# Moving the per-head mixer's steps, the query sums and the projection read-outs of a two-layer decoder step

## The chip, the cores and the metric

One NeuronCore of a Trainium2 chip runs the whole program. The metric is the device time of one execution in microseconds (us), taken as the median of several. Below, PE is TensorE's matmul, PEld its weight load, DVE VectorE, ACT ScalarE, POOL GpSimd and SP SyncE; a "q" behind an engine's name is its queue of DMA issues.

## The reference

Two layers of a decoder are computed for 512 prompt positions and 8 sample rows, with the same weights. All is fp32. Cut to what matters here:

```python
def even_layer(x, ...):                 # layer 0: 4 GLA heads and 4 retention heads
    h = rms_norm(x, norm_g) * (1 + scale) + shift
    qa, ka, va, ra, ga, qb, kb, vb, gb = split_cols(h @ w_in, EVEN_SIZES)
    ...                                 # per head: q, k are 512x128, v is 512x256
    o_inter = q * decay @ state
    scores = decay * (q @ k.T)          # within a chunk of 64 (retention: rotary q, k)
    o = o_inter + scores @ v
    state = decay * state + k_dec.T @ v # also for each of the 8 sample rows
    o = rms_norm(o) * silu(gate)
    return x + gate * (o @ w_out)

def odd_layer(x, ...):                  # layer 1: 8 heads
    qc, kc, vc, gc, ud, vd, gd = split_cols(h @ w_in, ODD_SIZES)
    qc, kc = rms_norm(qc, q_norm_g), rms_norm(kc, k_norm_g)
    # stick-breaking attention; the sample rows also read 16 pages of 128 cached keys and values each
    # chunked spatial gate: tril(w_s) @ rms_norm(gelu(vd)) + b_s, times gelu(ud), times silu(gd)
    return x + gate * (mixed @ w_out)
```

## The kernel before

Activations stand as 16 chunks of 128 features by 520 columns (512 positions and 8 sample rows), split into a high and a low part (`act_hi`, `act_lo`). A weight tile is 2048 x 128. It comes in two **units** of 1024 x 128 each: SP loads one into `raw`, ACT copies it to `w_hi` (`hi`), DVE writes the rest to `w_lo` (`lo`), and TensorE runs 48 matmuls per unit (8 chunks, three products, two halves of 260 columns) into one of two PSUM buffers `pt`. After the second unit of a tile some engine reads `pt` out into a buffer `G[n]`; this adds one to the semaphore `evac`. A `mod` unit is two matmuls of 512 columns for the conditioning vector.

Every engine runs the same function `walk` over the units of a **turn** (one head, or a group of tiles), and between units takes one step of a generator, the **mix**: `go_on(mix)` runs it to its next `yield`. The order on each engine is thereby written out by hand, and the engines meet only at semaphores. In layer 0 (`L0_ORDER`, 28 units, 12 of them tile units numbered u2, u3, u8, u9, u12, u13, u16, u17, u22, u23, u26, u27, the rest `mod` units) the mix is `passed(rest0(i - 1), first0(i))`: the steps of `rest0` of the head before come after u2 to u16, and the six steps of `first0`, 0 to 5, after u17, u21, u22, u23, u26 and u27. `first0` transposes v into the token order (semaphore `v_t`, read by ACT into `vtok` and by DVE into `srow0`), makes the decays (GLA) or rotates q and k (retention), multiplies them into q and k (`qk`), makes the scores (`sc`, `sct`) and the first four chunk products (`key_values(i, 0)`). DVE folds these into the running state (`state_steps`, `s_step`), and updates the eight sample rows' states `st` (`st_step`); for this POOL sends `srow0` to DRAM and back to all partitions (`vb_in`). `rest0` does the other four chunks, the sample outputs (`os`), the output (`o`), and its norm and gate (`o_n`, `g_sig`, `mixed`).

The last head's turn has its own mix, `last_passed`, with half steps inside u22, u23, u26 and u27 (`FINE`), into which the first steps of its own `rest0` are put; the rest of them follow in the first turn of `out0`, in which `take` makes `act_hi` and `act_lo` of the mixed values, which TensorE awaits chunk by chunk (`act_ready`).

Layer 1 has two parts. `l1a`: four turns of eight units for q (two turns) and vd (two turns). Its mix has 36 steps: the start of turn j is step 9j, and the step after its unit u is 9j + 1 + u. Squares of a pair of heads are made by ACT at the steps `Q_AT`, summed over features by TensorE at `Q_SUM`. `l1b`: a turn of ten units per head with eleven steps of `mix1` (step 0 at the start, step n after unit n - 1). It holds the attention and the spatial gate of one head, and also the keys and values of one sample row: DVE multiplies 16 cached key pages (`keys`, two pages a block), which POOL loads into two slots as they come free, and TensorE uses the 16 value pages (`value_pages`), which SP loads. In `l1b` ACT reads `pt` out, right after its copy `hi` of a unit, and DVE does not (`evac` is None in its `walk`).

Of the kernel before, what the change touches and what calls it, by code (L numbers as in the profile page):

```python
# [65 lines left out]
Q_AT, Q_SUM, V_AT = [4, 8, 13, 17], [5, 10, 14, 19], [22, 26, 31, 35]  # L66
# [57 lines left out]
def build(nc, a, o, cst):  # L124
    ctx = ExitStack()
    with ctx:
# [391 lines left out]
        def last_passed(rest, first, own):  # L518
# [9 lines left out]
            for n in range(3):  # L528
                go_on(own)
                yield  # L530
            yield
# [14 lines left out]
        def _(pe):  # L546
# [143 lines left out]
            def first0(i, gla):  # L690
                pe.wait_ge(s("evac"), i * 6 + (T_L0 + 2))
# [5 lines left out]
                for t in range(NT):  # L697
                    for d in range(2):
                        tr(M[1 + t // 2][:, 256 * (t % 2) + P * d:256 * (t % 2) + P * d + P],
                           G[d][:, P * t:P * t + P])  # L700
# [18 lines left out]
                yield  # L719
                yield  # L720

                pe.wait_ge(s("qk"), i + 1)
                for t in range(NT):
                    tr(M[0][:, P * t:P * t + P], G[3][:, P * t:P * t + P])
                for t in range(NT):
                    last = mm(M[2][:, P * t:P * t + P], G[3][:, P * t:P * t + P], G[2][:, P * t:P * t + P])
# [18 lines left out]
            def rest0(i):  # L745
                key_values(i, 1)
                yield
# [5 lines left out]
                last.then_inc(s("os"), 1)  # L753
                pe.wait_ge(s("s_step"), i * 8 + 8)
# [51 lines left out]
            def l1a_mix():  # L806
                for n in range(L1A_STEPS):
                    for r in range(4):
                        if n == Q_SUM[r]:
# [5 lines left out]
                    if n == Q_SUM[3] + 2:  # L815
# [29 lines left out]
            def mix1(i):  # L845
                first = isinstance(i, int) and i == 0

                yield
                yield
# [4 lines left out]
                if not first:  # L854
                    pick(i)
# [13 lines left out]
                mm(M[1][:, 0:8], ones[:, :], tmp[0][:, T:N])  # L869
                pe.wait_ge(s("vn"), i + 1)  # L870
                tr(M[2][:, 0:P], ws)
# [95 lines left out]
        def _(act):  # L967
# [14 lines left out]
            def walk(name, i, order, mix=None, ahead=(0, 1), fine=(), evac=None, par0=0):  # L982
# [3 lines left out]
                for u in range(2 * len(order)):  # L986
# [4 lines left out]
                    if evac is not None and u % 2:  # L991
                        act.wait_ge(s("pe_tile"), tile_no(name, i, u) + 1)
                        evac(u // 2, pt[(par0 + u // 2) % 2][:, :, 0:HALF]).then_inc(s("evac"), 1)
# [77 lines left out]
            def first0(i, gla):  # L1071
                if gla:
                    f(lah, la[:, :, bass.ds(i * P, P)], ACT.Copy).then_inc(s("lah"), 1)
                act.wait_ge(s("v_t"), i + 1)
                f(vtok[:, 0:2, :], M[1].rearrange("p (t d) -> p t d", t=2), ACT.Copy)
                f(vtok[:, 2:4, :], M[2].rearrange("p (t d) -> p t d", t=2), ACT.Copy).then_inc(s("vtok"), 1)
# [8 lines left out]
                yield  # L1085
                yield
# [105 lines left out]
            def l1a_mix():  # L1192
                for n in range(L1A_STEPS):
                    for r in range(4):
# [3 lines left out]
                        if n == Q_SUM[r]:  # L1198
# [8 lines left out]
                    if n == Q_SUM[3] + 2:  # L1207
# [945 lines left out]
```

## Time and profile before

| | |
|---|---|
| median of 3 runs | 2236.68 us (2233.88 to 2237.07) |
| the profiled execution's own time | 2236.68 us |
| its span, first to last instruction | 2235.1 us |
| busy share: PE, DVE, ACT, POOL | 95%, 52%, 27%, 9% |
| granted TensorE clock, mean | 0.970 |
| layer 0, one head's turn | about 93 to 94 us, 8 of them |
| `l1b`, one head's turn | about 83 to 88 us, 8 of them |

The rows below come from this one execution. A timeline row gives start and duration; overlapping instructions are merged into one row with a count, and in brackets stands the idle time before it and what ended it.

### The profile page before, as it was taken

What the parts mean: (1) busy time and instruction counts of PE and PEld (TensorE: products, weight loads), DVE (VectorE), ACT (ScalarE), POOL (GpSimd) and SP (SyncE); (2) the same over time, 40 slices, a digit from 0 to 9 for tenths busy, and PEclk for the clock granted to TensorE, in tenths of its full rate; (3) what the DMA queues carried; (4) which work ended last, traced back from release to release, by engine and by line L of the source; (5) the groups of instructions that cost most, each with busy time, mean ns of one, the idle gap of its engine ahead of it and who ended that gap; (6) DMA issues with size and microseconds to landing.
All of it is one profiled execution on the core that took longest, in us unless ns stands there. A gap on an engine that the chain in (4) does not pass through costs nothing.

```text
span 2235.1 us, 45304 instructions
## 1 busy us (share of the span) xinstructions
PE 2115.2 (95%) x16847; PEld 1870.3 (84%) x16847; DVE 1156.0 (52%) x3617; ACT 605.0 (27%) x773; POOL 199.7 (9%) x319
## 2 busy tenths in 40 slices
PE   6779999999999999899899988999999999999997
PEld 2258898888988888899789987888888888888997
DVE  1443544435445356543452576776677667635332
ACT  1322122221221212322233323333223323324221
POOL 0000101101011011000000001111101111000110
PEclk8889999999999999999899999999999999999999
DMA  9877666566665766334422466898788788753441
GB/s 319 298 227 243 184 196 197 175 215 193 206 192 184 225 188 189 102 113 116 163 76 86 124 217 219 265 301 271 253 289 278 256 276 272 246 181 104 131 134 57
DMA packets 401524, 444.97 MB, mean 199 GB/s; under 512 B 17268, under 2 KB 307406, under 8 KB 399807
## 3 DMA queue, kind: packets, MB, share of 16 engines
q1 hardware_dynamic: 359270, 311.99, 45.5%
q0 software_dynamic: 32288, 122.12, 16.0%
q10 hardware_dynamic: 9810, 8.73, 1.2%
q8 instruction: 103, 1.69, 0.3%
q14 instruction: 53, 0.43, 0.1%
HBM read 416.18 MB, written 26.61 MB: 198 GB/s over the span
## 4 chain that ended last, share of the span: by engine, by line
PE 80%; DVE 9%; DMA 5%; ACT 3%; issue 3%; SPq 0%; DVEq 0%; POOLq 0%; ACTq 0%
PE pt L548 64%; PE m L548 14%; DVE arena L1733 2%; DMA arena<-in_cache_k 2%; PE m L552 2%; DMA raw<-in_e_w_ada 1%; ACT arena L971 1%; ACT w_hi L971 1%; DVE w_lo L1349 1%; DMA arena<-in_o_k_norm_g 1%; PE pt L552 1%; DVE arena L1896 1%; DVE arena L1468 0%; DVE act_lo L1429 0%; DVE arena L1787 0%
## 5 line engine op out<-in xcount | busy, mean ns | idle before, releaser
L548 PE MATMUL pt<-act_hi,w_hi 128*128 128x260 f32 x4384 | 911.8, 290 | 36.8 <-DVE w_lo L1349 12.3
L548 PE MATMUL pt<-act_hi,w_lo 128*128 128x260 f32 x4384 | 891.7, 285 | 0.0
L548 PE MATMUL pt<-act_lo,w_hi 128*128 128x260 f32 x4384 | 890.8, 285 | 0.0
L548 PEld LDWEIGHTS pt<-act_hi,w_hi 128*128 128x128 f32 x4384 | 684.3, 191 | 99.7 <-issue 83.0
L1349 DVE TENSOR_TENSOR w_lo<-raw,w_hi 128x1024 fp32r<-128x1024 f32 x274 | 335.6, 1225 | 817.2 <-ACT w_hi L971 816.4
L548 PEld LDWEIGHTS pt<-act_lo,w_hi 128*128 128x128 f32 x4384 | 685.5, 191 | 0.0
L548 PEld LDWEIGHTS pt<-act_hi,w_lo 128*128 128x128 f32 x4384 | 685.4, 191 | 0.0
L971 ACT ACTIVATE w_hi<-raw 128x1024 fp32r<-128x1024 f32 x274 | 289.8, 1058 | 1143.9 <-PE pt L548 1127.2
L1733 DVE CUSTOM_DVE_ANT_0 arena<-arena 128x128 f32<-128x128 f32 x1024 | 224.4, 287 | 73.5 <-DMA arena<-in_cache_k 72.9
L971 ACT ACTIVATE arena<-arena 128x1040 f32<-128x1040 f32 (+8 forms) x191 | 158.1, 837 | 198.8 <-DVE arena L1833 79.1
L548 PE MATMUL m<-raw,cond 128*9 128x512 f32 x768 | 128.7, 640 | 22.4 <-DMA raw<-in_e_w_ada 20.2
L548 PE MATMUL m<-arena 128*128 128x256 f32 (+6 forms) x704 | 121.7, 383 | 4.0 <-DVE arena L1787 2.3
L1981 POOL DMA_DIRECT2D arena<-in_cache_k x128 | 67.7, 529 | 618.6 <-DVE arena L1733 310.6
L548 PEld LDWEIGHTS m<-arena 128*128 128x128 f32 (+4 forms) x704 | 76.3, 166 | 41.4 <-issue 15.5
L548 PEld LDWEIGHTS m<-raw,cond 128*9 128x9 f32 x768 | 16.5, 90 | 83.5 <-DMA raw<-in_e_w_ada 47.2
L552 PE MATMUL m<-c_ident,arena 128*128 128x128 f32 (+2 forms) x403 | 57.6, 275 | 19.6 <-DMA c_fold<-const_fold 8.7
L2052 POOL TENSOR_SCALAR arena<-arena 128x256 f32<-128x256 f32 x56 | 51.6, 922 | 225.9 <-DVE arena L1574 191.7
L548 PE MATMUL m<-arena,mod 128*8 128x256 f32 x1024 | 67.2, 380 | 0.0
L971 ACT ACTIVATE arena<-m 128x512 f32<-128x512 f32 (+2 forms) x93 | 49.8, 572 | 63.7 <-PE m L548 48.3
L548 PEld LDWEIGHTS m<-arena,ones 128*128 128x128 f32 (+1 forms) x236 | 40.8, 190 | 29.8 <-issue 14.3
L548 PE MATMUL m<-arena,ones 128*128 128x512 f32 (+3 forms) x236 | 59.5, 364 | 5.9 <-DVE arena L1662 5.9
L552 PEld LDWEIGHTS m<-c_ident,arena 128*128 128x128 f32 (+2 forms) x403 | 44.7, 142 | 21.4 <-DMA c_fold<-const_fold 8.7
(169 smaller groups left out, 1135.9 us busy)
## 6 DMA issues: line engine op xcount, KB each, us to landing
arena<-in_cache_k POOLq DMA_DIRECT2D x128, 512.0 KB, 4.9
arena<-in_cache_v SPq DMA_DIRECT2D x128, 512.0 KB, 5.3
raw<-in_o_w_in SPq DMA_DIRECT2D x112, 512.0 KB, 5.8
raw<-in_e_w_in SPq DMA_DIRECT2D x98, 512.0 KB, 4.6
raw<-in_e_w_ada SPq DMA_DIRECT2D x96, 512.0 KB, 5.8
raw<-in_o_w_ada SPq DMA_DIRECT2D x96, 512.0 KB, 5.3
raw<-in_e_w_out SPq DMA_DIRECT2D x32, 512.0 KB, 3.9
raw<-in_o_w_out SPq DMA_DIRECT2D x32, 512.0 KB, 4.7
```

The source lines that it names most:

```text
L548: return pe.matmul(out, lhsT, rhs, start=start, stop=stop, skip_group_check=True)
L552: return pe.transpose(out, x, ident[0:k, 0:k])
L971: return act.activation(out, x, fn, **kw)
L1349: tt(w_lo[:, b, :], raw[:, sl, :], w_hi[:, b, :].bitcast(F32), ALU.subtract)\
L1733: last = dve.tensor_tensor_reduce(kpage, kpage, qb[:, P * h:P * h + P], 1.0, 0.0, ALU.mult, ALU.add, to[:, 8 * p + h:8 * p + h + 1])
L1896: tt(z, z, m012[:, 0:SB_ALL], ALU.subtract).then_inc(s("lw"), 1)
L1981: pool.dma_start(pages[:, key_slot(p), :], ck[bass.ds(page, 1)].rearrange("n s d -> (n s) d"))\
L2052: pool.tensor_scalar(carry[:, n, :], S[:, (n - 1) % 2, :], small[:, 6 * (n // 2) + n % 2:6 * (n // 2) + n % 2 + 1], None, ALU.mult).then_i ...
```

## The change

Six things move, and one goes to another engine.

1. Layer 0, `first0`: the transposes of v (`v_t`) move from step 0 to step 3, behind a wait for `qk`. ACT's and DVE's copies of them (`vtok`, `srow0`) move from step 0 to step 3 too. The decays or rotations at step 1 no longer wait for `vtok` and `srow0`.
2. Layer 0, DVE: the decay of `st` moves from step 3 to step 4, and the eight `st_step` instructions move from step 4 to step 5, behind `state_steps(i, 0)`.
3. Layer 0, `rest0`: TensorE makes the sample outputs `os`, which wait for `st_step`, at step 0 ahead of `key_values(i, 1)`, where they stood at step 1 behind it. ACT's copies and two of DVE's six square sums follow them.
4. `last_passed`: a fourth step of the last head's `rest0` is taken inside its turn in place of an empty one.
5. `l1a`: the sums go from steps 5, 10, 14, 19 to 5, 9, 14, 18; DVE's use of them and the query column move with them.
6. `l1b`: `pick` goes one step earlier and into another PSUM bank, DVE's block `keys(7)` goes ahead of the work that ends in `rest`, and a transpose goes ahead of a wait.
7. `l1b`: DVE reads `pt` out in place of ACT.

```diff
@@ last_passed @@
-            for n in range(3):
+            for n in range(4):
                 go_on(own)
                 yield
-            yield
@@ TensorE, first0 @@
             def first0(i, gla):
-                pe.wait_ge(s("evac"), i * 6 + (T_L0 + 2))
+                yield
+                pe.wait_ge(s("evac"), i * 6 + (T_L0 + 4))
                 ...
-                for t in range(NT):
-                    for d in range(2):
-                        tr(M[1 + t // 2][...], G[d][:, P * t:P * t + P])
-                tr(M[0][0:NB, 0:P], G[0][:, T:N])
-                tr(M[0][0:NB, P:2 * P], G[1][:, T:N]).then_inc(s("v_t"), 1)
-                yield
-                pe.wait_ge(s("evac"), i * 6 + (T_L0 + 4))
-                pe.wait_ge(s("vtok"), i + 1)
-                pe.wait_ge(s("srow0"), i + 1)
                 ...
-                yield
-
                 pe.wait_ge(s("qk"), i + 1)
                 for t in range(NT):
+                    for d in range(2):
+                        tr(M[1 + t // 2][...], G[d][:, P * t:P * t + P])
+                tr(M[0][0:NB, 0:P], G[0][:, T:N])
+                tr(M[0][0:NB, P:2 * P], G[1][:, T:N]).then_inc(s("v_t"), 1)
+                yield
+
+                pe.wait_ge(s("srow0"), i + 1)
+                for t in range(NT):
                     tr(M[0][:, P * t:P * t + P], G[3][:, P * t:P * t + P])
+                pe.wait_ge(s("vtok"), i + 1)
@@ TensorE, rest0 @@
-                key_values(i, 1)
-                yield
                 pe.wait_ge(s("st_step"), i * 8 + 8)
                 pe.wait_ge(s("sct"), i + 1)
                 ...
                 last.then_inc(s("os"), 1)
+                key_values(i, 1)
+                yield
@@ TensorE, ACT and DVE, l1a_mix @@
-                        if n == Q_SUM[r]:
+                        if n == Q_AT[r] + 1:
@@ TensorE, pick and mix1 @@
-                    last = mm(M[2][:, 384 + 4 * e:388 + 4 * e], orow[:, P * e:P * e + P],
+                    last = mm(M[3][:, 384 + 4 * e:388 + 4 * e], orow[:, P * e:P * e + P],
                 ...
                 yield
+                if not first:
+                    pick(i)
                 yield
                 ...
-                if not first:
-                    pick(i)
@@ ACT, l1b @@
-                walk("l1b", i, L1B_ORDER, mix,
-                     evac=lambda k, x: f(G[L1B_TO[k]].rearrange("p (a n) -> p a n", a=2), x, ACT.Copy),
-                     par0=(T_L1B + odd) % 2)
+                walk("l1b", i, L1B_ORDER, mix)
@@ DVE, first0 @@
-                dve.wait_ge(s("v_t"), i + 1)
-                copy(srow0, M[0][0:NB, 0:256]).then_inc(s("srow0"), 1)
                 yield
                 yield
                 ...
                 yield
-                dve.wait_ge(s("st_in"), i * 16 + 16)
-                step(tt(st, st, small[:, 24:32].unsqueeze(2).to_broadcast([P, NB, 256]), ALU.mult))
+                dve.wait_ge(s("v_t"), i + 1)
+                copy(srow0, M[0][0:NB, 0:256]).then_inc(s("srow0"), 1)
                 yield
                 dve.wait_ge(s("sc"), i + 1)
                 stt(sct, ...).then_inc(s("sct"), 1)
+                dve.wait_ge(s("st_in"), i * 16 + 16)
+                step(tt(st, st, small[:, 24:32].unsqueeze(2).to_broadcast([P, NB, 256]), ALU.mult))
+                yield
+                state_steps(i, 0)
                 dve.wait_ge(s("vb_in"), ...)
                 for b in range(NB):
                     stt(st[:, b, :], ...).then_inc(s("st_step"), 1)
-                yield
-                state_steps(i, 0)
                 yield
@@ DVE, rest0 @@
+                dve.wait_ge(s("o_a"), i * 2 + 1)
+                squares((4, 5))
                 yield
                 dve.wait_ge(s("o_a"), i * 2 + 2)
-                squares(range(6)).then_inc(s("o_ss"), 1)
+                squares(range(4)).then_inc(s("o_ss"), 1)
@@ DVE, mix1 and l1b @@
                 yield
+                if not first:
+                    rows_picked(i)
                 dve.wait_ge(s("zs_l"), i + 1)
                 ...
                 yield
+                keys(7)
                 dve.wait_ge(s("z_l"), i + 1)
                 step(stt(za, z, 0.0, za, ALU.max, ALU.add))
                 masks(za).then_inc(s("rest"), 1)
-                keys(7)
                 yield
-                walk("l1b", i, L1B_ORDER, None, mix=mix)
+                walk("l1b", i, L1B_ORDER, lambda k, x: copy(halves(G[L1B_TO[k]]), x), (T_L1B + odd) % 2, mix=mix)
```

## Rows read from the trace of the kernel before

**Rows 1.** The page's part 1: busy time of each engine, share, instructions

```profile
PE 2115.2 (95%) x16847; PEld 1870.3 (84%) x16847; DVE 1156.0 (52%) x3617; ACT 605.0 (27%) x773; POOL 199.7 (9%) x319
```

**Rows 2.** PE by windows (length, busy, clock, DMA share, GB/s): one layer-0 turn, two of `l1b`

```profile
436.67:529.76 93.09, 92.63 (x765) 1.00 0.63 193
...
1449.52:1532.21 82.69, 82.56 (x689) 1.00 0.86 281
1532.21:1620.00 87.79, 84.46 (x690) 0.96 0.81 265
```

**Rows 3.** What PE waited for, whole span (us in total, times, longest)

```profile
PE m L548 <- DVE arena L1787: 2.3, 5, 1.4
```

**Rows 4.** Timelines of PE, then DVE, around steps 0 and 1 of a GLA head

```profile
488.77 1.25 PE L552 MATMUL m<-c_ident,arena 128*128 128x128 f32 x10
489.96 1.90 PE L548 MATMUL m<-raw,cond 128*9 128x512 f32 x16
492.32 0.46 PE L548 MATMUL m<-c_cum_mid,arena 128*128 128x128 f32 x2 [0.46 <-DVE arena L1528]
...
491.20 0.69 DVE L1523 TENSOR_SCALAR arena<-pt 128x520 f32<-128x520 f32 x1
```

**Rows 5.** Timelines of PE, then DVE: from the same head's step 4 to `rest0`

```profile
528.62 1.14 PE L548 MATMUL m<-arena 64*128 64x256 f32 x8
...
515.76 3.25 DVE L1561 SCALAR_TENSOR_TENSOR arena<-wide,arena 128x256 f32<-128x256 f32 x8
...
526.83 0.49 DVE L1581 SCALAR_TENSOR_TENSOR arena<-arena 128x256 f32<-128x256 f32 x1
```

**Rows 6.** DMA issues on POOL's queue (times, KB each, us to landing)

```profile
wide<-v_scratch POOLq DMA_DIRECT2D x7, 1024.0 KB, 5.0
...
v_scratch<-arena POOLq DMA_DIRECT2D x8, 8.0 KB, 4.8
```

**Rows 7.** Timelines of PE, then DVE: a retention head at the end of u23

```profile
693.27 1.05 PE L548 MATMUL m<-raw,cond 128*9 128x512 f32 x8
...
694.60 0.68 DVE L1549 TENSOR_TENSOR arena<-arena 128x512 f32<-128x512 f32 x1
```

**Rows 8.** Timelines of PE, then ACT: last head's turn and start of `out0`

```profile
888.61 1.13 PE L548 MATMUL m<-arena 64*128 64x256 f32 x8 [1.52 <-DVE arena L1581]
...
908.13 0.77 PE L548 MATMUL pt<-act_hi,w_hi 128*128 128x260 f32 x2 [3.77 <-DVE act_lo L1434]
...
915.14 0.48 PE L548 MATMUL pt<-act_hi,w_hi 128*128 128x260 f32 x2 [1.52 <-DVE act_lo L1434]
...
910.46 3.27 ACT L971 ACTIVATE arena<-arena 128x1040 f32<-128x1040 f32 x3 [2.85 <-DVE arena L1602]
```

**Rows 9.** Timeline of ACT at the end of `l1a`'s first turn

```profile
1176.18 1.06 ACT L971 ACTIVATE w_hi<-raw 128x1024 fp32r<-128x1024 f32 x1 [4.71 <-PE pt L548]
1179.14 1.08 ACT L971 ACTIVATE arena<-arena 128x1040 f32<-128x1040 f32 x1 [1.90 <-DVE arena L1781]
```

**Rows 10.** Timelines of DVE, PE and ACT: one `l1b` turn, steps 7 and 8

```profile
1483.40 1.48 DVE L1887 SCALAR_TENSOR_TENSOR arena<-arena 128x1280 f32<-128x1280 f32 x1
...
1489.17 1.22 DVE L1349 TENSOR_TENSOR w_lo<-raw,w_hi 128x1024 fp32r<-128x1024 f32 x1
...
1488.96 1.13 PE L548 MATMUL m<-arena,c_from_key 128*128 128x512 f32 x2
...
1489.05 0.58 ACT L971 ACTIVATE arena<-pt 128x520 f32<-128x520 f32 x1
```

**Rows 11.** PE by windows, columns as in rows 2: the clock at two idle stretches

```profile
190.00:193.40 3.40, 3.40 (x19) 0.53 1.14 322
...
1369.80:1372.00 2.20, 0.04 (x2) 1.00 0.99 370
1372.00:1378.00 6.00, 6.00 (x57) 1.00 0.61 219
```

**Rows 12.** What PE waited for between 186 and 190 us, columns as in rows 3

```profile
PE m L548 <- DVE arena L1357: 1.6, 1, 1.6
```

More of the change, by code:

```diff
@@ L63 @@
 TAKE1 = [8, 9, 10, 11, 12, 13, 14, 15, 0, 1, 2, 3, 4, 5, 6, 7]
-Q_AT, Q_SUM, V_AT = [4, 8, 13, 17], [5, 10, 14, 19], [22, 26, 31, 35]
+Q_AT, V_AT = [4, 8, 13, 17], [22, 26, 31, 35]
 L1A_STEPS = 36
@@ L719, in first0 @@
                 yield
-                yield
                 pe.wait_ge(s("qk"), i + 1)
                 for t in range(NT):
+                    for d in range(2):
+                        tr(M[1 + t // 2][:, 256 * (t % 2) + P * d:256 * (t % 2) + P * d + P],
+                           G[d][:, P * t:P * t + P])
+                tr(M[0][0:NB, 0:P], G[0][:, T:N])
[3 more added lines that the diff above has]
+                for t in range(NT):
                     tr(M[0][:, P * t:P * t + P], G[3][:, P * t:P * t + P])
+                pe.wait_ge(s("vtok"), i + 1)
                 for t in range(NT):
@@ L814, in l1a_mix @@
                             last.then_inc(s("q_ss"), 1)
-                    if n == Q_SUM[3] + 2:
+                    if n == Q_AT[3] + 4:
                         pe.wait_ge(s("q_col"), 1)
@@ L869, in mix1 @@
                 mm(M[1][:, 0:8], ones[:, :], tmp[0][:, T:N])
+                tr(M[2][:, 0:P], ws)
                 pe.wait_ge(s("vn"), i + 1)
-                tr(M[2][:, 0:P], ws)
                 tr(M[2][0:NB, P:2 * P], tmp[2][:, T:N]).then_inc(s("p0"), 1)
@@ L980, in hi, with walk @@
                 f(w_hi[:, tile_no(name, i if isinstance(i, int) else 0, u) % 2, :], raw[:, sl, :], ACT.Copy).then_inc(s("split_hi"), 1)
-            def walk(name, i, order, mix=None, ahead=(0, 1), fine=(), evac=None, par0=0):
+            def walk(name, i, order, mix=None, ahead=(0, 1), fine=()):
                 go_on(mix)
@@ L990, in walk @@
                         hi(name, i, split[u])
-                    if evac is not None and u % 2:
-                        act.wait_ge(s("pe_tile"), tile_no(name, i, u) + 1)
-                        evac(u // 2, pt[(par0 + u // 2) % 2][:, :, 0:HALF]).then_inc(s("evac"), 1)
                     if goes_on(name, order, u):
@@ L1085, in first0 @@
                 yield
+                act.wait_ge(s("v_t"), i + 1)
+                f(vtok[:, 0:2, :], M[1].rearrange("p (t d) -> p t d", t=2), ACT.Copy)
+                f(vtok[:, 2:4, :], M[2].rearrange("p (t d) -> p t d", t=2), ACT.Copy).then_inc(s("vtok"), 1)
                 yield
@@ L1197, in l1a_mix @@
                             f(pair_a, pair(r), ACT.Square).then_inc(s("q_sq"), 1)
-                        if n == Q_SUM[r]:
+                        if n == Q_AT[r] + 1:
                             act.wait_ge(s("q_ss"), r + 1)
@@ L1206, in l1a_mix @@
                         value_gate(r, n - V_AT[r])
-                    if n == Q_SUM[3] + 2:
+                    if n == Q_AT[3] + 4:
                         act.wait_ge(s("q_t"), 1)
@@ L1385, in walk @@
                     if order[u // 2] is TILE and u % 2 == 1:
-                        if t not in late and evac is not None:
+                        if t not in late:
                             read_out(t, u)
@@ L1764, in l1a_mix @@
                     for r in range(4):
-                        if n == Q_SUM[r] + 1:
+                        if n == Q_AT[r] + 2:
                             dve.wait_ge(s("q_rs"), r + 1)
@@ L1771, in l1a_mix @@
                         value_gate(r, n - V_AT[r])
-                    if n == Q_SUM[3] + 1:
+                    if n == Q_AT[3] + 2:
                         copy(qcol.rearrange("p (b h) -> p h b", b=NB), wide[:, 0:HC, T:N]).then_inc(s("q_col"), 1)
@@ L1857, in mix1 @@
                 if not first:
-                    rows_picked(i)
                     dve.wait_ge(s("gated"), i)
```

10 lines of the change are left out of this document (2 added, 8 removed).

## The prediction

> **What bounds the kernel now.** I read the page first. PE is busy 95% of the span, VectorE 52%, ScalarE 27% [rows 1], and the chain that ended last runs mostly through PE's matmuls. The windows by turn sharpen this: in a layer-0 turn PE is idle 0.46 us of 93.09, in an `l1b` turn 0.13 us of 82.69 [rows 2]. So no engine's work can be made faster for TensorE's gain: the change removes no matmul, and what it can win is at most the few waits left. What it can lose is any slack it uses up. The list of waits shows how small the first part is in `l1b`: 2.3 us on L1787 [rows 3]. Then I laid the timelines of all engines side by side for one turn of each kind, put the moved steps at their new places, and asked at each TensorE wait whether the releasing instruction, at its measured duration, is still early enough. Times below are inside the profiled execution, whose own time (2236.68 us, span 2235.1) is also the median of the runs, so the sum starts from 2236.7.
>
> **Step 1 of layer 0.** TensorE ends u17 at 488.77. Now come the transposes of v, then four `mod` units from 489.96 to 491.86, then a wait of 0.46 us and the decays [rows 4]. The transposes, 1.19 us, are cover: DVE ends the read-out of the tile u16, u17 at 491.89 [rows 4], and step 1 needs that with or without the change. With the transposes gone TensorE is through its `mod` units at 490.67 and waits until about 491.95, 1.27 us in place of 0.46. The transposes still cost their 1.19 us, later. So +0.8 us per head, and 7 heads (the eighth is taken below): **+5.6**.
>
> **The sample outputs.** Now DVE makes the eight `st_step` instructions (3.25 us) at 515.76, under unit u27, and `os` stands behind unit u3 of the next turn. After the change they follow `state_steps(i, 0)`, whose last instruction ends at 527.32, and `os` stands right behind u2, where TensorE now begins `key_values(i, 1)` at 528.62 [rows 5]. 527.32 + 3.25 = 530.57: TensorE waits 1.95 us, and nothing lies between to cover it. Everything from u27 on shifts alike, so this holds for retention heads too. `vb_in` is not what binds: from `srow0` it takes two transfers of 4.8 and 5.0 us [rows 6] and about 1.5 us of issuing, 11 us in all, and between step 3 and DVE's end of `state_steps(i, 0)` TensorE runs units u26 and u27 and the small work around them, over 16 us. 7 heads: **+13.7**.
>
> **The wait for `qk`.** Step 3 now puts TensorE behind `qk` at the end of u23, where it had none until u26. A GLA head is ready in time (three short DVE instructions behind a `lo`). A retention head is not: u23 ends at 693.27 and DVE's rotation only at 694.60 + 0.68 = 695.28 [rows 7]. Both start from the same earlier step, so the distance of 2.0 us stays. Heads 4, 5 and 6: **+6.0**. The eighth head's half steps give DVE the extra time, so none there.
>
> **The last head and `out0`.** `own` step 0 now begins with `key_values(7, 1)` after a wait of 1.52 us, at 888.61 [rows 8]. It will begin with `os`, behind `st_step`: DVE's state steps (end 888.55) start 0.75 us later, as the transposes of v (1.19) come into u22 to u23 less 0.4 saved at step 1, and 3.25 us come on top: 892.6, where TensorE arrives at about 887.9. A wait of 4.7, and the turn ends 4.7 us later, once u24 to u27 are added up. Then the fourth `own` step: ACT must do the three activations of the gate (3.27 us at 910.46 [rows 8]) before its first `act_hi`, where now they came behind four of them. Behind the end of u27: `hi` 1.06, `lo` 1.2, read-out 0.7, clamp 0.7, gate 3.3, first `act_hi` and `act_lo` 1.3: 8.3 us of waiting in place of 3.77, less the second wait of 1.52 that vanishes [rows 8]. 4.5 - 1.5 = 3.0, and some tenths for DVE's order. Together: **+8.0**.
>
> **The query sums.** Two of four are moved, from behind a unit to the start of a turn, where step n and step n - 1 have no unit between them. The unit before ends at 1176.1 and the squares at 1179.14 + 1.08 = 1180.22 [rows 9]. TensorE waits 4.1 us, twice: **+8.3**. Later steps are fixed to the units and shift along; the waits at the end of `l1a` and the start of `l1b` stay.
>
> **`l1b`.** DVE's chain from 1483.40 to the next `lo` at 1489.17 is `rest` and then `keys(7)`; turned round, `rest` is ready at 1489.2 and TensorE wants it at 1488.96 [rows 10]. +0.3, 7 times. Against it, key pages come free 2.4 us sooner, which can take up to half of the waits on L1787 [rows 3]. The read-out on DVE costs 0.69 us [rows 4] against ACT's 0.58 [rows 10]; five a turn fit where DVE waits for ACT's `hi` or a key page, and TensorE wants the buffer only a tile later. Without that cover it would be 0.7 us at a time before `lo`, up to 5 x 8 x 0.7 = 28 us; the list of waits gives no hint of it, since each `lo` is made a whole unit ahead, and a unit lasts 4.71 + 1.06 = 5.8 us [rows 9]. `pick` one step earlier puts one copy of 8 columns more ahead of DVE's `s_rest`, for which TensorE does not wait in the steady turns. Net **+1**. Here the Trainium skill speaks against the change: "VectorE: DVE Perf Modes", Specifications, has ScalarE placed closer to PSUM and VectorE closer to SBUF. The rows agree, by 0.11 us a read-out; on the critical path that would be 40 x 0.11 = 4.4 us, and hidden it is nothing.
>
> Idle time alone: 5.6 + 13.7 + 6.0 + 8.0 + 8.3 + 1 = **42.6 us**.
>
> **What the clock adds.** A wait can cost twice. After a 1.6 us wait [rows 12] the granted clock was 0.53 for 3.4 us [rows 11], nearly all of it at 1.2 in place of 2.4 GHz, so TensorE lost about 1.6 us more. The turn with 3.3 us of idling was busy 1.9 us longer at equal work [rows 2]. But across 2.2 us of idling and the 6 us behind it the clock stayed at 1.00 [rows 11]. The three new waits of over 4 us I charge like those 3.3 us, 1.9 each: **+5.8**. Of the ten of 2.0 us I let half fall to the lower level, at 1.7: **+8.5** (0 to 17). Of the seven of 1.3, a quarter: **+3** (0 to 12). By the Trainium skill, "TensorE: Matmul & The Clock Gate", Why this matters for your kernels, only gaps clearly longer than these two kinds throw the clock back; by that the last two terms are nothing and the sum would be 2285 us. On this the rows are divided: the row at 190 us does not agree, the other does.
>
> Sum: 42.6 + 5.8 + 8.5 + 3 = 59.9, so **2296 us**.
>
> **Rivals.** (a) *The short waits leave the clock alone*: TensorE comes back at 2.4 GHz from every wait of 2 us and less: 2236.7 + 42.6 + 5.8 = 2285. The 2.2 us row [rows 11] speaks for it, the 190 us row against. Chance 0.2. (b) *They nearly all drop it*: 48.4 + 17 + 12 = 77, 2314. Chance 0.1. (c) *The long-lead waits are shorter than worked out*, because TensorE, slowed by a lower clock after one wait, arrives late at the next, or DVE reorders more kindly; only the `l1a` waits, the boundary and half the rest remain: 8.3 + 8 + 13 + 5.8 = 35, 2272. Chance 0.12. (d) *DVE becomes the bound in `l1b`*: the read-outs add 5 x 0.69 = 3.5 us a turn, and if a key page comes late, read-out and `lo` queue behind it. At 1 us for each of 20 read-outs, 2316. For it: the key pages already make DVE wait. Against: they are fetched sooner. Chance 0.06. (e) *The other side*: step 1 is rid of its wait for `srow0`, 8 x 0.46 = 3.7 us, and with the waits on L1787 gone too (2.3) the time is 2230.7. For it: that wait is there now [rows 4]. It decides only if DVE's read-out of u16, u17 ends 1.2 us sooner than now, before the `mod` units do, and if some cover that I have not seen lies over `os`, `qk` and the squares, each of which is dearer than all it wins. Chance 0.03. (f) *Nothing measurable*: the waits fall where TensorE would idle anyway; in turns 99.5% busy there is no such place. 0.02.
>
> **Chances and range.** The forecast (all terms, 2289 to 2305) has 0.47, (a) to (f) the rest. The range 2270 to 2316 takes in (a), (c) and (b) and leaves out about 0.15. This kernel's measurement tells 0.2%, 4.5 us, from no change. Faster 0.03, same 0.02, slower 0.95.
>
> **What would show each step.** The profile after should have, among TensorE's waits: seven or eight of 1.3 us ahead of the decays and rotations, on DVE's read-out (L1523's successor); seven of 2 us plus one of 4.7 on the `st_step` instruction; three of 2 us on `qk`; two of 4.1 us on ACT's squares in `l1a`; one of about 8 us ahead of `out0`. A GLA turn should be 2.8 us longer plus the clock's share, a retention turn 4.7 us plus that. `l1b` turns should stay within 1 us. I am wrong if DVE reaches `st_step` before TensorE ends u2, if the granted clock falls in every turn or in none, or if `l1b` turns grow by several us, which would mean that `lo` is late behind read-outs.

## The result: 2.8% slower, and where the time went

The changed kernel takes 2300.8 us, median of 4 runs (2293.0 to 2308.4), beside 2236.9 for the kernel before on the same chip: a ratio of 1.0284, 95% interval 1.0246 to 1.0323, so 64 us more (55 to 72). The forecast was 2296 in a range of 2270 to 2316.

The profiled execution of the changed kernel had a time of its own of 2311.7 us, 11 above its median. A second profile of the same kernel, taken as one of the experiments (called "again" below), had 2298.1. The two together say what is fixed in this kernel and what is not.

First what TensorE waited for, the changed kernel's first profile (total us, times, longest), the lines that answer to [rows 3, 4, 5, 7, 8, 9]:

```profile
PE m L547 <- DVE arena L1555: 20.2, 8, 5.1
...
PE pt L547 <- DVE act_lo L1426: 11.1, 3, 8.5
...
PE m L547 <- DVE arena L1515: 9.8, 8, 1.3
...
PE m L547 <- ACT arena L969: 8.4, 2, 4.2
...
PE m L547 <- DVE arena L1781: 7.5, 8, 3.9
...
PE m L551 <- DVE arena L1539: 6.1, 3, 2.1
```

L1555 is `st_step`, L1426 the last `act_lo` before `out0`, L1515 DVE's read-out ahead of step 1, L969 ACT's squares, L1781 the masks in `l1b` (L1787 before), L1539 the rotation behind `qk`. In the second profile the same list has these lines:

```profile
PE m L547 <- DVE arena L1555: 20.2, 8, 5.1
...
PE m L547 <- DVE arena L1515: 9.7, 8, 1.3
...
PE m L547 <- DVE arena L1781: 4.4, 8, 1.0
```

In layer 0 the waits agree to 0.1 us, in `l1b` they don't. Now one GLA turn after another, from decays to decays, in the first profile (length, busy, clock, DMA share, GB/s):

```profile
212.87:311.93 99.06, 95.61 (x764) 0.97 0.59 184
311.93:410.90 98.97, 95.65 (x765) 0.97 0.59 182
```

and in the second:

```profile
209.36:308.45 99.09, 95.65 (x764) 0.97 0.59 184
308.45:404.31 95.86, 92.54 (x764) 1.00 0.61 188
404.31:500.30 95.99, 92.54 (x764) 1.00 0.60 187
```

Both kinds of turn occur in one and the same kernel. A turn at a clock of 1.00 is 2.8 us longer than the 93.09 of [rows 2] and TensorE is busy for as long as before: that is the 0.8 and 2.0 us of idling. A turn at 0.97 is busy 3.0 us longer on top, for the same instructions. Within such a turn the clock is at 1.2 GHz for two stretches, here behind the wait at step 1 and the wait for `st_step` of one head (first profile):

```profile
511.40:514.80 3.40, 3.40 (x18) 0.51 1.14 319
552.50:555.80 3.30, 3.30 (x17) 0.50 0.57 163
```

The second profile has the same wait of 1.26 us at 307.2 and one of 2.05 at 346.0, and behind both of them TensorE went on at 2.4 GHz:

```profile
310.00:313.40 3.40, 3.40 (x30) 1.00 1.17 322
348.01:351.40 3.39, 3.38 (x35) 1.00 0.27 51
```

The whole difference to the span before, stage by stage. The landmarks are: from the first head's decays to the last head's, from there to TensorE's wait for the second norm's squares, from there to the first `s_rest`, and from there to one and the same place in the last turn of `l1b`:

| us more than before | predicted | first profile | second profile |
|---|---|---|---|
| seven turns of layer 0 | 25.3 idle + 11.5 clock = 36.8 | 43.0 | 36.0 |
| last head and start of `out0` | 8.0 + 1.9 = 9.9 | 10.4 | 10.4 |
| second norm and `l1a` | 8.3 + 3.8 = 12.1 | 13.6 | 14.0 |
| `l1b` | 1 | 8.3 | 4.8 |
| ahead of the first decays | 0 | -0.2 | -3.7 |
| sum | 59.8 (59.9 before rounding the parts) | 75.1 | 61.5 |

The windows behind the first, third and fourth line, of the kernel before:

```profile
213.06:866.69 653.63, 650.13 (x5325) 1.00 0.64 197
1100.66:1351.45 250.79, 220.60 (x1669) 0.92 0.43 138
1351.45:2002.91 651.46, 639.74 (x5254) 0.98 0.81 263
```

and of the changed kernel, first profile:

```profile
212.87:909.49 696.62, 666.83 (x5324) 0.97 0.60 185
1153.88:1418.26 264.38, 223.82 (x1671) 0.91 0.41 131
1418.26:2077.97 659.71, 641.77 (x5255) 0.98 0.79 259
```

In the first line idle time grew from 3.5 to 29.8 us and busy time by 16.7 us. Each profile shows one execution, and executions of the changed kernel lie up to 19 us apart; what can be held against the forecast's 59.9 us to a few us is the median's 64, not a single profile's sum.

### The profile page after: what moved, and what is told of

Read it like the earlier page. It is cut to its first block, busy times and chain, and to the rows that moved or that the text cites. A ratio compares the mean times of both kernels' runs of the same rounds, so it can differ in the third digit from the quotient of the medians.

```text
span 2310.2 us, 45308 instructions
## 1 busy us (share of the span) xinstructions
PE 2146.0 (93%) x16847; PEld 1888.8 (82%) x16847; DVE 1179.9 (51%) x3657; ACT 587.0 (25%) x733; POOL 201.9 (9%) x319
## 4 chain that ended last, share of the span: by engine, by line
PE 68%; DVE 15%; DMA 6%; issue 5%; ACT 4%; DVEq 0%; SPq 0%; ACTq 0%; POOLq 0%; POOL 0%
PE pt L547 54%; PE m L547 12%; DVE arena L1727 4%; DMA arena<-in_cache_k 4%; ACT w_hi L969 2%; ACT arena L969 2%; PE m L551 2%; DVE w_lo L1341 1%; DMA raw<-in_e_w_ada 1%; DVE arena L1555 1%; DMA arena<-in_o_k_norm_g 1%; DVE arena L1573 1%; PE pt L551 1%; DVE arena L1515 1%; DVE arena L1891 1%
## 5 line engine op out<-in xcount | busy, mean ns | idle before, releaser
L547 PE MATMUL pt<-act_hi,w_hi 128*128 128x260 f32 x4384 | 918.2, 291 | 42.2 <-DVE w_lo L1341 13.3
L969 ACT ACTIVATE w_hi<-raw 128x1024 fp32r<-128x1024 f32 x274 | 289.8, 1058 | 1159.9 <-PE pt L547 1143.0
L1727 DVE CUSTOM_DVE_ANT_0 arena<-arena 128x128 f32<-128x128 f32 x1024 | 224.7, 287 | 60.6 <-DMA arena<-in_cache_k 60.3
L969 ACT ACTIVATE arena<-arena 128x1040 f32<-128x1040 f32 (+8 forms) x191 | 158.1, 837 | 230.5 <-DVE arena L1827 83.0
L547 PE MATMUL m<-raw,cond 128*9 128x512 f32 x768 | 133.8, 663 | 16.4 <-DMA raw<-in_e_w_ada 14.1
L547 PE MATMUL m<-arena 128*128 128x256 f32 (+6 forms) x704 | 128.0, 412 | 21.0 <-DVE arena L1555 20.2
L547 PE MATMUL m<-arena,ones 128*128 128x512 f32 (+3 forms) x236 | 65.5, 392 | 14.4 <-ACT arena L969 8.4
L969 ACT ACTIVATE arena<-m 128x512 f32<-128x512 f32 (+2 forms) x93 | 49.9, 573 | 96.1 <-PE m L547 73.8
```

The lines of the kernel that those rows point to most:

```text
L547: return pe.matmul(out, lhsT, rhs, start=start, stop=stop, skip_group_check=True)
L969: return act.activation(out, x, fn, **kw)
L1727: last = dve.tensor_tensor_reduce(kpage, kpage, qb[:, P * h:P * h + P], 1.0, 0.0, ALU.mult, ALU.add, to[:, 8 * p + h:8 * p + h + 1])
```

## The experiments

Changes in us are the ratio less one, times 2237, with the 95% interval.

**1. The query sums alone** (the kernel before with this):

```diff
-Q_AT, Q_SUM, V_AT = [4, 8, 13, 17], [5, 10, 14, 19], [22, 26, 31, 35]
+Q_AT, Q_SUM, V_AT = [4, 8, 13, 17], [5, 9, 14, 18], [22, 26, 31, 35]
```

The steps of the query column's transpose stay where they were, as in the changed kernel.

> The kernel before with the change to the query sums of l1a alone (sums at n = 5, 9, 14, 18). The theory (each exposed wait costs its idle time, and in addition what TensorE loses at its lower clock after it): two waits of 4.2 us on ScalarE's squares, and 6.8 us at the lower clock after each, as in the profile of the changed kernel, so 8.4 of idling and 4 to 7 for the clock: 2249 to 2252 us. The rival that the clock costs nothing here: 2245. The rival that the time is given back later, since DVE and ScalarE gain a lead: 2240 or less.

Measured 2249.75, ratio 1.0053 (1.0037 to 1.0070): +11.9 us (8.3 to 15.7). Its two waits:

```profile
PE m L548 <- ACT arena L971: 8.3, 2, 4.2
```

The stretch of the second norm and `l1a`:

```profile
1097.86:1362.31 264.45, 226.07 (x1671) 0.91 0.41 131
```

13.7 us longer than before: 8.2 of waiting, and TensorE is busy 5.5 us longer. That is 2.7 for each wait as a net figure; a fall later in the same stretch is 3.4 us long here and 6.8 in the kernel before, which takes about 1 us off. The rival that the clock costs nothing, 2245 us, lies at the lower end of the interval and is excluded by the 5.5 us of busy time. The rival of a gain later falls: behind this stretch the two profiles differ by 1.2 us only. Ahead of it they differ by 2.8 us, where the programs are the same.

**2. The sample outputs alone** (TensorE's side; ACT's copy moves with `os`, and DVE's `st_step` goes behind `state_steps(i, 0)`):

```diff
             def rest0(i):
-                key_values(i, 1)
-                yield
                 pe.wait_ge(s("st_step"), i * 8 + 8)
                 ...
                 last.then_inc(s("os"), 1)
+                key_values(i, 1)
+                yield
```

> The kernel before with one move in layer 0: the eight st_step instructions behind state_steps(i, 0), and os ahead of key_values(i, 1). The theory: seven waits of 2.0 us and one of 3.6 in the last head, 17.8 us of idling; with the clock falling after six or seven of them at 1.7 each, 2265 to 2267 us in all. The rival that waits of 2 us leave the clock alone: 2254.5. The rival that most of os's wait was only shifted from another place: under 2245.

Measured 2260.86, ratio 1.0095 (1.0079 to 1.0111): +21.3 us (17.7 to 24.8), some 5 us under the theory's figure. A turn in which the clock held, and one in which it fell once:

```profile
209.57:304.70 95.13, 92.53 (x765) 1.00 0.62 190
...
399.69:496.36 96.67, 94.02 (x765) 0.98 0.60 186
```

The first is 2.0 us longer than before, the wait alone; the second 1.5 more. In this profile the clock fell after three of the seven waits of 2 us, where I had expected six. The seven waits are as the theory has them; the last head's is 4.9 us where I had expected 3.6, and the number of falls is lower.

**3. The same, with the transposes of v behind `qk`** (all of first0's moves of the change):

```diff
                 pe.wait_ge(s("qk"), i + 1)
                 for t in range(NT):
+                    for d in range(2):
+                        tr(M[1 + t // 2][...], G[d][:, P * t:P * t + P])
```

> The sample outputs' move and, on top, the transposes of v behind qk in step 3. The theory: beside the second kernel of this series seven or eight times 0.8 us at step 1 and 2.0 us three times on qk, 12 us of idling, and the clock falling after half of the waits of 1.3 us and one to three of those on qk, 7 to 11 us: 19 to 23 us above that kernel, about 2287 us. The rival that short waits leave the clock alone: 12 us above it. The rival that the transposes of v were no cover (the decays then wait for something else): 6 us above it, for qk alone.

Measured 2280.66, ratio 1.0191 (1.0167 to 1.0214): +42.7 us (37.4 to 47.9), 21 above the second kernel, give or take 6. Its waits are those of the change:

```profile
PE m L548 <- DVE arena L1562: 20.1, 8, 5.0
...
PE m L548 <- DVE arena L1522: 9.6, 8, 1.3
...
PE m L552 <- DVE arena L1546: 6.1, 3, 2.1
```

The rivals gave 12 and 6 us above the second kernel; 21 speaks for the theory. The transposes of v were cover at step 1.

**4. The changes to `l1b` alone** (read-outs on DVE, `keys(7)` ahead of the rest, `pick` and a transpose earlier).

> The kernel before with the changes to l1b alone: read-outs on VectorE, keys(7) ahead of the rest, pick and the transpose of ws earlier. The theory, with the waits that the changed kernel shows there: 5 us more on the masks' instruction ahead of between, and one or two falls of the clock, 2242 to 2246 us. The rival of the prediction (net 1 us): 2238. The rival that the read-outs make lo late: over 2250.

Measured 2243.87, ratio 1.0026 (1.0013 to 1.0039): +5.8 us (2.9 to 8.7). The prediction's 1 us lies outside. Its profile fell on the fastest of its 12 runs (2234.9, 9 under the median), so it can't show where the 5.8 us are. (`l1b` is taken up again below, by the windows of all profiles.)

**5. The waits filled.** If the clock's share is caused by the idle time, then work without a purpose in the waits must remove it, although it wins back no idle time. The changed kernel, with

```diff
+            def fill(out, n):
+                for _ in range(n):
+                    pe.matmul(out, ones[:, :], ones[:, :], start=True, stop=True, ...)
...
+                fill(M[0][:, 0:P], 5)
                 pe.wait_ge(s("evac"), i * 6 + (T_L0 + 4))
...
+                fill(M[2][:, 0:P], 9)
                 pe.wait_ge(s("st_step"), i * 8 + 8)
```

The wait for `sct` goes ahead of the nine products, which overwrite the PSUM bank that `sct` is made from.

> The changed kernel with work put into two of its waits: nine products of ones with ones, 128x128, ahead of the wait for st_step (into M[2], which os overwrites), and five ahead of the decays at step 1 (into M[0]). At 0.21 us each they fill 1.9 of 2.0 us and 1.1 of 1.3 us. The theory: the idle time itself isn't won back, but the clock stays up, and what is left over of the 64 us when 43 us of idling, and 6 us for the clock after the waits of over 4 us, are taken away, some 13 to 16 us, goes: about 2286 us. The rival that the falls of the clock have another cause than these waits: 2301, as the changed kernel. The rival that the fillers, slower after an earlier fall, make TensorE late: 2303 or more.

Measured 2296.18, ratio 1.0259 (1.0241 to 1.0277): 5.6 us under the changed kernel by the ratios and not 15, and since the changed kernel's own interval is 17 us wide, only the turns can decide. Where it works, it works fully. The nine products in a head's wait for `st_step` (each stands as two instructions in the trace), and a GLA turn:

```profile
440.68 2.17 PE L551 MATMUL m<-ones 128*128 128x128 f32 x18
443.03 1.07 PE L547 MATMUL m<-arena 128*32 128x256 f32 x16 [0.18 <-DVE arena L1561]
```

```profile
211.58:307.50 95.92, 95.73 (x793) 1.00 0.61 190
```

The turn is 2.8 us longer than before at a clock of 1.00, as in the best turns of the second profile, and so are the next two (95.88 and 95.90). There is no fall in the GLA turns at all, where the first profile of the changed kernel had eight and the second two. What spoiled the sum stands in a retention turn, a wait on TensorE's own issuing, with a fall of 6.8 us behind it, beside one fall after each of two waits for `qk`, which were not filled:

```profile
732.16 1.90 PE L547 MATMUL m<-raw,cond 128*9 128x512 f32 x8 [3.18 <-issue]
```

**6. The read-outs of `l1b` alone** (ACT's read-out goes, DVE's comes):

```diff
-                walk("l1b", i, L1B_ORDER, None, mix=mix)
+                walk("l1b", i, L1B_ORDER, lambda k, x: copy(halves(G[L1B_TO[k]]), x), (T_L1B + odd) % 2, mix=mix)
```

> The kernel before with the five read-outs of an l1b turn on VectorE alone. The theory (they are hidden, as each lo is made a unit ahead): 2237 to 2239 us, no difference that can be told. The rival that they carry the 6 us of the changes to l1b (the read-outs queue ahead of lo or of the steps' own work): 2242 to 2244, with w_lo or the masks' instruction as TensorE's new waits.

Measured 2240.53, ratio 1.0007 (0.9996 to 1.0019): +1.6 us (-0.9 to 4.2), which can't be told from nothing.

**7. The order of `keys(7)` alone.**

```diff
+                keys(7)
                 dve.wait_ge(s("z_l"), i + 1)
                 step(stt(za, z, 0.0, za, ALU.max, ALU.add))
                 masks(za).then_inc(s("rest"), 1)
-                keys(7)
```

> The kernel before with keys(7) ahead of the rest's masks alone. The theory: it carries what the changes to l1b cost, 0.3 to 0.9 us of waiting in each of seven turns and a fall of the clock here and there: 2240 to 2243 us. The rival (key pages that come free sooner take as much away): 2236 to 2238.

Measured 2236.73, ratio 0.9997 (0.9985 to 1.0009): -0.7 us (-3.4 to 2.0). Its waits on the masks:

```profile
PE m L548 <- DVE arena L1787: 1.9, 8, 0.3
```

That is the 0.3 us a turn which the prediction had worked out. That it also ended the 2.3 us of [rows 3] isn't shown: the kernels of experiments 1, 2, 3, 8 and 11 leave `l1b` as it was, and this line of theirs is between 0.7 and 3.4 us. In the time the order is worth nothing either way that can be told, and my theory for this run (2240 to 2243 us) falls.

**8. The kernel before with its own long waits filled** in the same way: 17 products ahead of `out0`, 26 and 20 about the second norm's sums, 9 and 36 at the start of `l1b`.

> The kernel before with products of ones put into its own long waits: 17 ahead of the first tile of out0 (a wait of 3.8 us), 26 and 20 about the sums of the second norm (5.9 and 4.7), 9 ahead of l1b (3.8) and 36 ahead of the first s_rest (8.3), at 0.21 us each. The theory (the clock falls after such waits cost half of what TensorE does at 1.2 GHz behind them, about 5.3 us of work at 908, 5.6 at 1290 and 5.6 at 1351; at 1113 act_lo is the bound): 6 to 8 us less, about 2230 us, faster than both kernels. The rival that what the clock gives back is waited off at the next act_lo or key page: 2235 to 2238.

Measured 2235.82, ratio 0.9992 (0.9982 to 1.0001): -1.8 us (-4.0 to 0.2), no difference that can be told, and less than the 6 to 8 us of the theory. The profile fell on the fastest of its 12 runs (2230.3). The records of the clock have 87 us at 1.2 GHz in this profile against 136 before, and at the median nearly nothing of it reaches the end. Behind the norm's sums the time gained is waited off at once, unit by unit (gaps of 2.1, 2.0 and 1.8 us where there were 1.4, 1.4 and 1.2), because DVE's `act_lo` sets the pace there. The rival holds within the interval. It was the one attempt at a version faster than both, and it isn't one.

**9. Filled with few instructions**: as 5, with two products of 128x512 in place of nine of 128x128 and one in place of five.

> As the kernel with its waits filled, but with few instructions: two products of 128x512 ahead of the wait for st_step in place of nine of 128x128, one ahead of the decays in place of five. That kernel had a wait of 3.2 us on TensorE's own issuing in the second retention head, where the changed kernel has none, and a fall of 6.8 us behind it. The theory (the wait comes with the 112 added instructions): it is gone or shorter, and the time is 4 to 6 us under 2296, about 2291. The rival (it comes for another reason): again about 2296. The rival that a fill of 1.7 and 0.85 us leaves so much of the waits that the clock falls as before: 2300.

Measured 2293.79, ratio 1.0249 (1.0236 to 1.0263), 7.8 us under the changed kernel. The profile fell on its slowest run (2304.1). The seven turns of layer 0:

```profile
213.07:894.67 681.60, 671.39 (x5367) 1.00 0.61 189
```

That is 28.0 us more than before, where the changed kernel had 43.0 and 36.0; one fall is left. The wait on issuing in the retention turn is gone. But two of 2.5 and 2.2 us stand in `l1b`, where the changed kernel has none, beside two (3.4 and 4.3 here) that stand at the same places in every kernel, and its waits on the masks were 7.9 us in this profile. The time doesn't decide between the theory (2291) and the first rival (2296): it lies between them, 2.2 us under the fifth kernel by the ratios, with intervals wider than that. The profile shows the wait in the retention turn gone, as the theory has it, and others in new places, which I had not thought of. That the number of instructions is what moves them isn't shown.

**10. `pick` and the transpose of ws alone.**

```diff
-                    last = mm(M[2][:, 384 + 4 * e:388 + 4 * e], orow[:, P * e:P * e + P],
+                    last = mm(M[3][:, 384 + 4 * e:388 + 4 * e], orow[:, P * e:P * e + P],
```

> The kernel before with pick one step earlier (into M[3]), its copy ahead of s_rest, and the transpose of ws ahead of the wait for vn. All changes to l1b together gave 5.8 us (2.9 to 8.7), the read-outs alone 1.6 (-0.9 to 4.2) and keys(7) alone -0.7 (-3.4 to 2.0). The theory that the rest is pick's: 2240 to 2243 us. The rival that it comes only from all of them together (VectorE's order is tight only then): 2236 to 2238. The prediction had nothing for it.

Measured 2237.24, ratio 1.0001 (0.9990 to 1.0013): +0.2 us (-2.2 to 2.9). The three parts measured alone are 1.1 us in all, give or take some 4.5, and together they gave 5.8, give or take 2.9. The difference is inside the noise, so the times don't say whether the parts add up or not.

The windows of `l1b` tell more, as they leave out the other stages. From TensorE's masks product of the first turn to that of the eighth, for the kernel before, the read-outs, the order of `keys(7)` and `pick` alone, in this order:

```profile
1404.66:1998.70 594.04, 584.91 (x4821) 0.98 0.82 266
...
1403.91:2003.24 599.33, 588.30 (x4821) 0.98 0.80 262
...
1406.11:2002.80 596.69, 586.45 (x4817) 0.98 0.80 263
...
1400.84:1999.25 598.41, 584.83 (x4820) 0.98 0.81 264
```

| kernels | the same stretch, us |
|---|---|
| `l1b` as before (before, 1, 2, 3, 8, 11) | 592.8 to 595.7, mean 593.8 |
| one part (6, 7, 10) | 599.3, 596.7, 598.4 |
| all parts (4, 5, changed again, changed) | 595.6, 599.4, 597.7, 601.0 |
| all parts, two more waits on issuing (9) | 610.5 |

Each part alone lies above all six profiles without any, by 1 to 3.6 us over the longest of them, and as high as the kernels with all parts. The read-outs alone have one wait of 2.6 us on the masks and two falls behind it; `pick` alone has 5.7 us of waits on the masks, seven of them, where `l1b` as before has 0.7 to 3.4. These are single executions, and the medians of the whole kernel don't show it; but they speak against parts that cost nothing by themselves.

**11. The fourth own step alone**, with the squares of the sample rows first.

```diff
-            for n in range(3):
+            for n in range(4):
                 go_on(own)
                 yield
-            yield
```

> The kernel before with the fourth own step in the last head of layer 0 and the squares of the sample rows made first. The theory: one wait of about 8.3 us ahead of out0 in place of 3.8 and 1.5, so 3.0 us of idling, and 2 us for the clock: 2241 to 2242 us. The rival that the work taken out of out0 pays it back: 2237. What is left of the 64 us beside the other parts is 3.7.

Measured 2237.28, ratio 1.0004 (0.9992 to 1.0016): +0.9 us (-1.8 to 3.6). The stretch from the last head's decays on, here and before:

```profile
864.87:937.74 72.87, 62.81 (x490) 0.93 0.41 125
```

```profile
866.69:937.26 70.57, 63.74 (x490) 0.95 0.43 130
```

2.3 us longer: idle time grew by 3.2 and busy time fell by 0.9. The interval holds the 2.3 as well as nothing, so the timing doesn't decide; in the windows 0.9 of the 3.2 us of new waiting comes back as less busy time.

**12. The changed kernel once more.**

> The changed kernel once more, with a profile. The theory (where a wait of 1.3 or 2 us falls against the clock's own course is chance, so the falls differ from execution to execution while the waits don't): the same waits within 0.2 us in layer 0, but another set of falls there, and a time that goes with their number: fewer than the eleven of the first profile if it is near the median of 2301, at 1.7 us each. The rival (the falls are fixed by the kernel): the same eleven.

2298.1 us in the one run that was profiled. Six falls behind the waits of 1.3 and 2 us in layer 0 where the first profile had eleven, at unchanged waits. Of the 13.6 us between the two executions the seven turns hold 7.0, `l1b` 3.5 and the time ahead of the first decays 3.5. The falls are not fixed by the kernel.

The parts measured alone, 11.9 + 42.7 + 5.8 + 0.9, make 61.3 of the 64 us, which is well inside the noise of either (some 8 us).

How the seven turns of layer 0 divide, by their windows and the records of the clock (falls are stretches at 1.2 GHz):

| kernel | longer than before | more idle | more busy | falls | busy per fall |
|---|---|---|---|---|---|
| 2, sample outputs | 19.1 | 14.9 | 4.2 | 3 | 1.4 |
| 3, with the values | 38.2 | 26.1 | 12.1 | 8 | 1.5 |
| changed, again | 36.0 | 26.2 | 9.8 | 6 | 1.6 |
| changed | 43.0 | 26.3 | 16.7 | 11 | 1.5 |
| 9, filled | 28.0 | | | 1 | |

The last has its idle time filled with work, so only its length compares: 26.3 and one fall.

## Why the prediction came out as it did

**Step 1 of layer 0** (+0.8, seven times): waits of 9.8 us in eight heads in place of 4.2, which is 0.7 each. The third kernel has them and the second has not. The step is right, its size 0.1 us a head too large.

**The sample outputs** (13.7): 15.1 us in seven waits. Each is 2.0 to 2.2 and not 1.95, since eight `st_step` instructions in a row took 3.48 us at the new place, as in this row of the changed kernel, and 3.25 at the old [rows 5].

```profile
547.59 3.48 DVE L1555 SCALAR_TENSOR_TENSOR arena<-wide,arena 128x256 f32<-128x256 f32 x8
```

**`qk`** (6.0): 6.1 us in three waits, in every kernel that has this move.

**The last head and `out0`** (8.0, and 1.9 for the clock): waits of 5.1 and 8.5 us, where 4.7 and 8.3 were worked out, and the stretch is 10.4 us longer in both profiles. The two terms are off all the same, and their errors cancel. Before, and in the changed kernel's first profile:

```profile
866.69:1100.66 233.97, 225.43 (x1834) 0.99 0.41 120
...
909.49:1153.88 244.39, 229.07 (x1844) 0.97 0.40 115
```

Idle time grew by 6.8 us and not 8.0, since the wait of 1.5 us ahead of `key_values(7, 1)`, which `os`'s wait replaced, was not taken off the sum. Busy time grew by 3.6 us and not 1.9. Done alone, the fourth own step gave 2.3 of the 3.0 us.

**The query sums** (8.3, and 3.8): 8.3 of idling, exact; for the clock 5.5 in the first experiment. I charged a long wait like the 3.3 us of [rows 2]. The clock was low for 6.8 us about that wait too, but it fell early in it, and only 4.1 us of the low stretch lay behind it. About each wait of 4.2 us it is 6.1 to 6.3 us, as in these two windows of the kernel before and of the first experiment:

```profile
1598.81:1602.92 4.11, 4.11 (x19) 0.50 1.09 364
...
1177.60:1183.73 6.13, 6.13 (x16) 0.50 0.23 69
```

So the term was 1.7 us too small in that experiment. In the changed kernel itself the stretch has 10.4 us more idle and 3.2 us more busy time. Behind the norm's sums its gaps on `act_lo` are 2.0, 2.0 and 1.8 us, where the kernel before has 1.4, 1.4 and 1.2, much as in the eighth experiment; what changed them here was not tried.

**What the clock adds** (the short waits, 8.5 + 3): I let half of the waits of 2 us fall and a quarter of those of 1.3, at 1.7 each, 6.75 falls. The four profiles that have these waits unfilled show 21 falls in 37 of the longer and 7 in 24 of the shorter, at 1.4 to 1.6. That the short waits cause the falls is shown by the filled kernels: behind the 30 waits of 1.1 to 2.2 us that they fill there is no fall, and behind their six waits for `qk`, which were left as they were, there are three. So rival (a) is out, with 11 and 6 falls in the two profiles of the changed kernel, and (b), that nearly all of its 18 short waits drop the clock, came closer in the one than in the other. The row at 190 us and the row at 1370 [rows 11] did not contradict each other: both answers are given to waits of the same length. By the Trainium skill, "TensorE: Matmul & The Clock Gate", Why this matters for your kernels, only idle gaps between bursts of matmuls that are longer than all of these throw the clock back; these traces don't agree, with 28 falls after 61 waits of 1.1 to 2.2 us.

**`l1b`** (net 1): the term that was mis-sized. It measured 5.8 us (2.9 to 8.7), and the 4.8 us between the two are more than the forecast's whole distance from the 64 us, 4.1. The prediction gave `keys(7)` 0.3 us a turn, which was measured, and read-outs and `pick` nothing. Alone, all three are within the noise in the kernel's time; in the windows of `l1b` each is 3 to 5.5 us longer than the mean without them, in one profile each. So either these two terms were put at nothing wrongly, or the parts cost more when they meet; the runs don't separate the two. One turn, in the changed kernel's first profile, shows what can happen when they meet. A key page came 4.1 us late; the read-out and the next `lo` queued behind it, so the chain to `z_abs` was late too; ACT's next `hi` waited behind its logarithm, and `keys(7)` with its 3.5 us then stood between that `lo` and the rest (DVE, key reads in between left out; L1727 is a key read, L1906 the read-out, L1883 the rest):

```profile
1797.32 0.29 DVE L1727 CUSTOM_DVE_ANT_0 arena<-arena 128x128 f32<-128x128 f32 x1 [4.08 <-DMA arena<-in_cache_k]
...
1799.03 0.69 DVE L1906 COPY arena<-pt 128x520 f32<-128x520 f32 x1
1799.64 1.22 DVE L1341 TENSOR_TENSOR w_lo<-raw,w_hi 128x1024 fp32r<-128x1024 f32 x1
...
1808.37 1.23 DVE L1341 TENSOR_TENSOR w_lo<-raw,w_hi 128x1024 fp32r<-128x1024 f32 x1 [3.27 <-ACT w_hi L969]
1809.52 0.28 DVE L1727 CUSTOM_DVE_ANT_0 arena<-arena 128x128 f32<-128x128 f32 x1
...
1812.91 1.48 DVE L1883 SCALAR_TENSOR_TENSOR arena<-arena 128x1280 f32<-128x1280 f32 x1
```

TensorE was ready at 1811.49 and began here:

```profile
1815.39 2.07 PE L547 MATMUL m<-arena,c_from_key 128*128 128x512 f32 x2 [3.90 <-DVE arena L1781]
```

Had the rest stood ahead of `keys(7)`, it would have been ready some 3.4 us sooner. One such turn is 3.9 us of waiting and a fall. The second profile has none, and the ninth kernel one (4.19). This is read from rows, not shown by a run: how often it comes, and what makes up the rest of the 5.8 us, stays open. The prediction had named `l1b` turns that grow by several us as a sign of being wrong, for `lo` being late behind read-outs. In the first profile two of the seven grew by 3.7 and 2.6 us, but TensorE's waits on `w_lo` are 13.3 us against 12.3 before and those on the masks 7.5 against 2.3: the sign came in part, by another path.

Rival (c), the long-lead waits shorter than worked out, is excluded by the list of waits; (d), 20 us from the read-outs, by the 1.6 us (4.2 at most) that they cost alone; (e) and (f) by the result.

**How much of the hit is luck.** The waits of layer 0, of `qk` and of the query sums are the mechanism, and they are there one by one. That the total comes within 4 us is in part chance: `l1b` alone was 4.8 too small, in the last head two errors cancel, and two executions of the changed kernel differ by 13.6 us.

## What to carry to other kernels

On an engine that is 99% busy, an instruction that looks idle-neutral where it stands may be the cover for somebody's latency: lay the timelines of all engines side by side, ask at each wait when its releaser ends after the move, and add the waits that appear, less those that they replace. Here that was right to 4% in the seven turns of layer 0 (25.3 us against 26.3). Add to each short wait a chance of a fall of the clock, at half of what the engine then does at the lower level, and take more than one profile before blaming or crediting a kernel for its falls. An edit too small for the kernel's time to show can stand out in the window of its stage: in `l1b` six profiles of unchanged code lie within 3 us of each other, where the kernel's own runs spread over 14. Whether slack that several edits use has to be charged once for all of them together was not shown here.

## What the runs showed that I had not expected

- Identical waits in the identical kernel gave eleven falls of the clock in one execution and six in another. This alone moved the seven turns by 7 us, 0.3% of the kernel. One and the same wait of 1.6 us near 187 us stands in all fourteen profiles; the clock fell behind it in eleven of them and not in those of experiments 2, 3 and 8.
- Filling a wait with idle work keeps the clock up (GLA turns of 95.9 us in every case, where the same kernel unfilled has 99.0 when it falls twice and 95.9 when it doesn't), but only pays where TensorE is the bound behind the wait. In the kernel before, 49 us less at 1.2 GHz were worth 1.8 us at the median, 4 at the most.
- The waits on TensorE's own issuing move between kernels: two of 3.2 and 3.4 us before (3.6 and 3.7, then 3.9 and 4.0 in the changed kernel's two profiles), a third of 3.2 us in the fifth kernel with 112 products more, and four of 2.2 to 4.3 us in the ninth, with other places. What sets them isn't shown.
